# Moving the PSUM copies of the router's transposes behind the scaling and norm work on ScalarE

## Chip, cores and metric

The kernel runs on one core of a Trainium2 chip. The metric is the device time of one execution in microseconds (us), lower is better.

## What is computed

One layer of a diffusion trunk: filters for a long convolution, an input projection, two kinds of attention, the Hyena convolution, an output projection with a gated residual, and a mixture of 16 experts whose tokens each expert picks by router scores. The change lies in the stage between the convolution and the experts:

```python
mix = concat([rmsnorm(a, out_g_attn), rmsnorm(y_h, out_g_hyena)]) @ w_out
x = x + g1 * mix
h2 = rmsnorm(x, norm2_g) * (1.0 + sc2) + sh2
aff = softmax(h2 @ w_router)          # 16 experts; the experts then choose rows by aff
```

## The kernel before

The program is a series of phases with a barrier of all engines between them. Within a phase every engine has its own hand-written instruction list, and semaphores order them. An engine never passes an instruction that waits.

The phase in question is `mix_and_route` (tiles named `mix_...`, with some of the buffers named `carry_...`). The 1280 rows are treated as NTT = 10 tiles of 128 rows. All four engines loop over `t`, and the work on a tile is spread over several passes of the loop:

- TensorE, from `t` = 2 on: `transposes(t-3)` (8 transposes of tile t-3's `h2` by a matmul with the identity into banks 4 and 5, L2194), then the output projection of tile `t` in two halves, b = 0 and 1, of 24 matmuls with 512 columns each (L2182 to L2184), then `logits(t-3)` (16 matmuls of 16 columns in the trace, L2203). `logits(q)` waits for `s_hT` 2q+2, that is, for both copies described next.
- ScalarE: two copies of banks 4 and 5 into SBUF (`wraw[:, 1, :]`, L2087, each raises `s_hT`) for tile t-3; `a_scaled(t)` (two scalings from PSUM into `tb`, L2062, each after its half of the projection); `norm(t-1)` (the sum of squares, L2068, and a square root, L2070, which waits for VectorE's reciprocal L2154).
- VectorE: for tile `t` two sums into `tb` (L2141) and a product (L2148); for tile t-1 six small operations for 1/rms (L2153 to L2159) and the scaled row (L2163); for tile t-3 a copy of the logits to SBUF (L2168).
- GpSimd: adds x to tile `t` (L2033), then the shift to tile t-1 (L2037), which completes `h2`.
- SyncE issues the loads of x and the stores of x and `h2`.

The transposes of tile q also wait for `h2` of tile q, and for the copies of tile q-1, which free their banks. In the last three passes (t = 10, 11, 12) there is no projection left, only transposes, copies and logits of tiles 7, 8 and 9. What limits TensorE's wait at the logits is one line of it:

```python
def logits(q):
    pe.wait_ge(s_hT, 2 * q + 2)
```

Of the kernel before, what the change touches and what calls it, by code (L numbers as in the profile page):

```python
# [33 lines left out]
NTT = T // 128  # L34
# [1897 lines left out]
def mix_and_route(nc, a, g, carry):  # L1932
# [4 lines left out]
    with Phase(nc, "mix") as ph:  # L1937
# [36 lines left out]
        def mixed(k):  # L1974
            return carry.at(k) if k < 4 else y[:, k - 4, :]
# [6 lines left out]
        def unit_bank(n, part):  # L1982
            return bank[2 * (n if n < START else n % 2) + part]
# [11 lines left out]
        @block.sync  # L1995
        def _(sp):
            for f in (2, 3):
                sp.dma_start(carry.at(f), g["MIXT"][f * 128:(f + 1) * 128, :]).then_inc(s_at, 16)
            for c in range(2):
                sp.dma_start(wraw[:, c, :], a["w_out"][4 + c]).then_inc(s_w[c], 16)  # L2000
            sp.dma_start(sst[:], g["SS"]).then_inc(s_ssa, 16)
            row(sp, 0, 1, s_g1)
            for c in range(2):
                sp.wait_ge(s_wl, c + 1)
                sp.dma_start(wraw[:, c, :], a["w_out"][6 + c]).then_inc(s_w[c], 16)
            sp.dma_start(wr[:], a["w_router"]).then_inc(s_wrl, 16)
            sp.wait_ge(s_ml, 4)
            for t in range(2):
                sp.dma_start(xb[t], a["x"][t * 128:(t + 1) * 128, :]).then_inc(s_x[t], 16)
            sp.wait_ge(s_ml, 8)  # L2010
            sp.wait_ge(s_dgr, NTT)
            for n, c in ((1, 1), (2, 1), (0, 0), (1, 0), (2, 0)):
                row(sp, n, c, s_row)
            for t in range(NTT):
                if t >= 2:
                    sp.wait_ge(s_x1st[t % 2], 16 * (t // 2))
                    sp.wait_ge(s_h, t - 1)
                    sp.wait_ge(s_ss, t - 1)
                    sp.dma_start(xb[t % 2], a["x"][t * 128:(t + 1) * 128, :]).then_inc(s_x[t % 2], 16)
                if t:  # L2020
                    store(sp, t - 1)
            store(sp, NTT - 1)
            for b in range(2):
                sp.wait_ge(s_x1st[b], 16 * (NTT // 2))
            for b in range(3):
                sp.wait_ge(s_h2st[b], 16 * ((NTT + 2 - b) // 3))
# [18 lines left out]
        @block.scalar  # L2045
        def _(act):
            def m_high(k):
                if k in (2, 3):
                    act.wait_ge(s_at, 32)
                act.activation(mh[:, k, :], mixed(k), ACT.Copy).then_inc(s_mh, 1)  # L2050

            def w_high(c):
                act.wait_ge(s_w[c % 2], 16 * (c // 2 + 1))
                act.activation(wh2[:, c, :], wraw[:, c % 2, :], ACT.Copy, scale=g["gains"][:, 20 + c:21 + c]).then_inc(s_wh, 1)

            def a_scaled(t):
                for b in range(2):
                    n = 2 * t + b
                    act.wait_ge(s_unit, n + 1)
                    if b == 0 and t:  # L2060
                        act.wait_ge(s_x1, t)
                    act.activation(tb[:, b * 512:b * 512 + 512], unit_bank(n, 0)[:], ACT.Copy, scale=d2[:, t:t + 1]).then_inc(s_ta, 1)  # L2062

            def norm(t):
                act.wait_ge(s_x1, t + 1)
                if t:
                    act.wait_ge(s_ss, t)
                act.activation(squares[:], xb[t % 2], ACT.Square, accum_out=ss[:, t:t + 1]).then_inc(s_ss, 1)  # L2068
                act.wait_ge(s_rt, 2 * t + 1)
                act.activation(root[:, t:t + 1], r2[:, t:t + 1], ACT.Sqrt).then_inc(s_rt, 1)  # L2070

            for k in range(4):
                m_high(k)
            for c in range(4):
                w_high(c)
                m_high(4 + c)
            act.wait_ge(s_r, 1)
            act.activation(root2[:], q2[:], ACT.Sqrt).then_inc(s_root, 1)
            act.wait_ge(s_steps, 6)
            for t in range(NTT + LAG):  # L2080
                q = t - LAG
                if q >= 0:
                    for b in range(2):
                        act.wait_ge(s_tr, 2 * q + b + 1)
                        if q:
                            act.wait_ge(s_lg, q)
                        act.activation(wraw[:, 1, b * 512:b * 512 + 512], bank[4 + b][:], ACT.Copy).then_inc(s_hT, 1)  # L2087
                if t < NTT:
                    a_scaled(t)
                if 1 <= t <= NTT:  # L2090
                    norm(t - 1)
            act.wait_ge(s_lm, 1)
            for q in range(NTT):
                ins = act.activation(aff[:, q, :], lg[:, q, :], ACT.Exp, bias=lm[:, q:q + 1], accum_out=lsum[:, q:q + 1])
            ins.then_inc(s_ex, 1)
# [832 lines left out]
```

## Time and profile before

| what | value |
|---|---|
| median of 3 runs | 3615.59 us (3607.1 to 3615.65) |
| profiled execution | 3615.59 us, its span 3613.8 us |
| TensorE busy | 3365.0 us, 93% of the span |
| VectorE, ScalarE, GpSimd busy | 65%, 53%, 24% |
| mean granted TensorE clock | 0.961 of 2.4 GHz |

The span runs from the first to the last instruction of the profiled execution; some 1.8 us of its time lie around it. Busy shares are means over all phases, so they don't say what bounds one phase.

### The profile page before, as it was taken

To read this page: it belongs to the slowest core of one execution; us is meant where nothing else is said; L and a number is where in the kernel's file an instruction comes from. 1 tells how busy PE (TensorE), PEld (TensorE's weight loads), DVE (VectorE), ACT (ScalarE), POOL (GpSimd) and SP (SyncE) were. 2 spreads that over 40 slices of the span, in tenths; PEclk is the share of its full clock that TensorE was granted. 3 is DMA by queue.
4 is the path that set the end of the run, shared out by engine and by line. 5 is a ranking of instruction groups with operands and counts; after the bars stand their busy time and mean duration, and the time that the engine had idled before them with its cause. 6 is when DMAs were issued, how large, how long until landed. Compare 5 with 4: busy or idle time off the path is not lost.

```text
span 3613.8 us, 59248 instructions
## 1 busy us (share of the span) xinstructions
PE 3365.0 (93%) x23327; PEld 3135.2 (87%) x23327; DVE 2362.5 (65%) x3103; ACT 1918.2 (53%) x3180; POOL 877.7 (24%) x1126
## 2 busy tenths in 40 slices
PE   4878999899899948999999999999999999999997
PEld 2545788788787838999999999999999999999997
DVE  6765323177665566777777776776776777776776
ACT  2223322156312225666666676676676676666675
POOL 1330100011441313232132132132232232232231
PEclk8979999999999968999999999999999999999998
DMA  3545342253775337888788788888888888888895
GB/s 137 181 172 196 105 129 79 91 144 121 269 240 201 113 116 227 262 266 261 256 266 262 257 263 261 262 258 262 262 259 263 261 256 264 261 258 258 259 308 184
DMA packets 223953, 790.60 MB, mean 219 GB/s; under 512 B 28365, under 2 KB 32857, under 8 KB 219452
## 3 DMA queue, kind: packets, MB, share of 16 engines
q1 hardware_dynamic: 205356, 721.17, 60.5%
q0 software_dynamic: 18320, 65.65, 6.4%
q8 instruction: 185, 3.03, 0.3%
q14 instruction: 92, 0.75, 0.1%
HBM read 729.46 MB, written 57.26 MB: 218 GB/s over the span
## 4 chain that ended last, share of the span: by engine, by line
PE 60%; DVE 2%; ACT 0%; issue 0%; POOL 0%; DMA 0%; ACTq 0%; DVEq 0%; POOLq 0%
PE exp_ps L2706 27%; PE exp_py L2706 14%; PE exp_ps L2708 10%; PE exp_py L2708 5%; PE exp_ps L2705 2%; PE exp_ps L2689 1%; DVE exp_lo L126 0%; PE exp_py L2705 0%; PE exp_pr L2698 0%; PE exp_pp L2699 0%; DVE exp_idx L2279 0%; DVE exp_affT L2281 0%; DVE exp_val L2278 0%; DVE exp_xb L2623 0%; DMA exp_xp<-hidden_rows,exp_next_q 0%
## 5 line engine op out<-in xcount | busy, mean ns | idle before, releaser
L2706 PE MATMUL exp_ps<-exp_xt,exp_hi 128*128 128x320 f32 x5632 | 1444.8, 342 | 2.5 <-DVE exp_xt L2588 1.3
L126 DVE TENSOR_TENSOR exp_lo<-exp_raw,exp_hi 128x1024 fp32r<-128x1024 f32 x1056 | 1369.2, 1329 | 81.3 <-ACT exp_hi L122 78.5
L122 ACT ACTIVATE exp_hi<-exp_raw 128x1024 fp32r<-128x1024 f32 x1056 | 1116.4, 1058 | 429.9 <-PE exp_py L2708 231.4
L2708 PE MATMUL exp_ps<-exp_xt,exp_lo 128*128 128x160 f32 x4928 | 1163.5, 236 | 0.0
L2706 PEld LDWEIGHTS exp_ps<-exp_xt,exp_hi 128*128 128x128 f32 x5632 | 1009.8, 189 | 3.9 <-DVE exp_xt L2588 1.7
L2708 PEld LDWEIGHTS exp_ps<-exp_xt,exp_lo 128*128 128x128 f32 x4928 | 940.8, 191 | 0.0
L2706 PE MATMUL exp_py<-exp_hid,exp_hi 128*128 128x320 f32 x2816 | 757.6, 350 | 0.0
L2708 PE MATMUL exp_py<-exp_hid,exp_lo 128*128 128x160 f32 x2688 | 634.3, 236 | 0.0
L2457 POOL TENSOR_TENSOR exp_hd<-exp_sl,exp_s 128x160 f32<-128x160 f32 x352 | 284.9, 810 | 1023.7 <-ACT exp_sl L2556 1023.7
L2706 PEld LDWEIGHTS exp_py<-exp_hid,exp_hi 128*128 128x128 f32 x2816 | 528.6, 188 | 1.3
L2708 PEld LDWEIGHTS exp_py<-exp_hid,exp_lo 128*128 128x128 f32 x2688 | 514.0, 191 | 0.0
L2660 DVE TENSOR_TENSOR exp_s<-exp_ps,exp_cpy 128x320 f32<-128x320 f32 x352 | 172.7, 490 | 386.8 <-ACT exp_cpy L2561 386.8
L2459 POOL TENSOR_TENSOR exp_hid<-exp_hd,exp_hid 128x160 fp32r<-128x160 f32 x352 | 201.5, 572 | 351.8 <-ACT exp_hid L2552 351.8
L2561 ACT ACTIVATE exp_cpy<-exp_ps 128x320 f32<-128x320 f32 x352 | 153.3, 435 | 213.2 <-PE exp_ps L2706 211.7
L2705 PE MATMUL exp_ps<-exp_xt,exp_lo 128*128 128x160 f32 x704 | 193.2, 274 | 0.0
L503 PE MATMUL proj_bank<-proj_hh,proj_hi 128*128 128x512 f32 (+1 forms) x480 | 170.6, 355 | 2.0 <-DVE proj_lo L126 2.0
L504 PE MATMUL proj_bank<-proj_hl,proj_hi 128*128 128x512 f32 (+1 forms) x480 | 170.7, 356 | 0.0
L505 PE MATMUL proj_bank<-proj_hh,proj_lo 128*128 128x512 f32 (+1 forms) x480 | 170.4, 355 | 0.0
L362 ACT ACTIVATE proj_xr<-proj_bank 128x256 f32<-128x256 f32 (+1 forms) x44 | 19.9, 461 | 225.6 <-PE proj_bank L505 225.6
L2593 DVE SCALAR_TENSOR_TENSOR exp_ye<-exp_py,g_mod,exp_cy 128x128 f32<-128x128 f32 x128 | 44.8, 350 | 139.4 <-ACT exp_cy L2498 139.2
L2705 PEld LDWEIGHTS exp_ps<-exp_xt,exp_lo 128*128 128x128 f32 x704 | 131.8, 187 | 0.0
L2552 ACT ACTIVATE exp_hid<-exp_hd 128x160 fp32r<-128x160 f32 x352 | 113.0, 321 | 31.1 <-POOL exp_hd L2457 31.1
(416 smaller groups left out, 4474.4 us busy)
## 6 DMA issues: line engine op xcount, KB each, us to landing
exp_raw<-in_w SPq DMA_DIRECT2D x1056, 512.0 KB, 4.6
hy_table<-in_basis_s POOLq DMA_DIRECT2D x64, 512.0 KB, 5.3
carry_tiles<-in_w_ada SPq DMA_DIRECT2D x24, 1024.0 KB, 5.5
proj_raw<-in_w_in SPq DMA_DIRECT2D x24, 512.0 KB
filt_raw<-in_kbasis_s SPq DMA_DIRECT2D x18, 512.0 KB
spectrum_s<-filt_spec SPq DMA_DIRECT2D x34, 256.0 KB, 2.1
carry_flex<-spectrum_s SPq DMA_DIRECT2D x16, 512.0 KB, 3.8
features<-proj_xr SPq DMA_DIRECT2D x12, 512.0 KB, 3.0
```

What stands on the lines that cost most here:

```text
L122: act.activation(self.hi[:, c % self.ns, :], self.raw[:, c % self.nr, :], ACT.Copy).then_inc(self.hi_done, 1)
L126: dve.tensor_tensor(self.lo[:, c % self.ns, :], self.raw[:, c % self.nr, :], self.hi[:, c % self.ns, :].bitcast(F32), ALU.subtract).then_i ...
L503: pe.matmul(out, whi, hh[:, k, c0:c0 + w], start=(k == 0), stop=False)
L504: pe.matmul(out, whi, hl[:, k, c0:c0 + w], start=False, stop=False)
L505: mm = pe.matmul(out, wlo, hh[:, k, c0:c0 + w], start=False, stop=(k == KT - 1))
L2457: pool.tensor_tensor(hd[:, b], sl[:, b], s13[:, b, 1], ALU.mult).then_inc(s_hd, 1)
L2459: pool.tensor_tensor(hid[:, j, CAP:2 * CAP], hd[:, b], hid[:, j, 0:CAP].bitcast(F32), ALU.subtract).then_inc(s_hid, 1)
L2561: act.activation(cpy[:, j % 2], ps[:, 2 * (j % 2):2 * (j % 2) + 2, CAP:2 * CAP], ACT.Copy).then_inc(s_cp, 1)
L2660: dve.tensor_tensor(s13[:, j % 2], ps[:, 2 * (j % 2):2 * (j % 2) + 2, 0:CAP], cpy[:, j % 2], ALU.add).then_inc(s_add, 1)
L2705: pe.matmul(out[:, 0:CAP], wl, rhs[:, 0:CAP], start=False, stop=False)
L2706: mm = pe.matmul(out[:, 0:2 * CAP], wh, rhs, start=first, stop=last)
L2708: mm = pe.matmul(out[:, 0:CAP], wl, rhs[:, 0:CAP], start=False, stop=False)
```

## The change

On ScalarE, the two copies of tile t-3 are issued at the end of pass `t`, behind `a_scaled(t)` and `norm(t-1)`, and no longer at its start. No instruction is added or removed, no wait is changed, and no other engine's list is touched.

```diff
@@ scalar, in mix_and_route
             for t in range(NTT + LAG):
+                if t < NTT:
+                    a_scaled(t)
+                if 1 <= t <= NTT:
+                    norm(t - 1)
                 q = t - LAG
                 if q >= 0:
                     for b in range(2):
@@
                         if q:
                             act.wait_ge(s_lg, q)
                         act.activation(wraw[:, 1, b * 512:b * 512 + 512], bank[4 + b][:], ACT.Copy).then_inc(s_hT, 1)
-                if t < NTT:
-                    a_scaled(t)
-                if 1 <= t <= NTT:
-                    norm(t - 1)
             act.wait_ge(s_lm, 1)
```

## Rows read from the trace of the kernel before

**Rows 1.** The page: busy time by engine; TensorE's busy tenths in 40 slices.
```profile
PE 3365.0 (93%) x23327; PEld 3135.2 (87%) x23327; DVE 2362.5 (65%) x3103; ACT 1918.2 (53%) x3180; POOL 877.7 (24%) x1126
...
PE   4878999899899948999999999999999999999997
```

**Rows 2.** Stretches: us, busy of each engine, granted clock, DMA share, GB/s.
```profile
1192.00:1286.00 94.00, 94.00 (x498) 80.52 (x497) 47.58 (x76) 25.67 (x50) 33.48 (x14) 1.00 0.38 120
...
1292.00:1304.00 12.00, 8.67 (x39) 7.76 (x38) 5.05 (x11) 2.72 (x7) 4.68 (x2) 0.50 0.33 131
```

**Rows 3.** Timeline of TensorE, one full pass: start, duration, instruction, idle before.
```profile
1204.12 1.85 PE L2203 MATMUL mix_bank<-mix_wr,mix_wraw 128*128 128x16 f32 x16
1205.82 1.07 PE L2194 MATMUL mix_bank<-g_ident,carry_flex 128*128 128x128 f32 x8
...
1217.41 0.39 PE L2184 MATMUL mix_bank<-mix_wh,mix_ml 128*128 128x512 f32 x1
1217.64 1.85 PE L2203 MATMUL mix_bank<-mix_wr,mix_wraw 128*128 128x16 f32 x16
```

**Rows 4.** Timeline of ScalarE in the same pass.
```profile
1204.31 0.69 ACT L2062 ACTIVATE carry_flex<-mix_bank,mix_d 128x512 f32<-128x512 f32 x1 [4.75 <-PE mix_bank L2184]
1204.90 1.05 ACT L2068 ACTIVATE mix_squares<-carry_flex 128x1024 f32<-128x1024 f32 x1
...
1207.34 0.20 ACT L2070 ACTIVATE mix_root<-mix_r 128x1 f32<-128x1 f32 x1 [1.30 <-DVE mix_r L2154]
1207.45 1.06 ACT L2087 ACTIVATE mix_wraw<-mix_bank 128x512 f32<-128x512 f32 x2
1212.40 0.69 ACT L2062 ACTIVATE carry_flex<-mix_bank,mix_d 128x512 f32<-128x512 f32 x1 [3.89 <-PE mix_bank L2184]
```

**Rows 5.** Timeline of TensorE at the phase's end.
```profile
1286.98 1.07 PE L2194 MATMUL mix_bank<-g_ident,carry_flex 128*128 128x128 f32 x8
1289.73 3.59 PE L2203 MATMUL mix_bank<-mix_wr,mix_wraw 128*128 128x16 f32 x16 [1.68 <-ACT mix_wraw L2087]
1295.38 1.97 PE L2194 MATMUL mix_bank<-g_ident,mix_wraw 128*128 128x128 f32 x8 [2.06 <-POOL mix_wraw L2037]
1298.04 3.60 PE L2203 MATMUL mix_bank<-mix_wr,mix_wraw 128*128 128x16 f32 x16 [0.69 <-ACT mix_wraw L2087]
1301.47 1.95 PE L2194 MATMUL mix_bank<-g_ident,carry_flex 128*128 128x128 f32 x8
```

**Rows 6.** Timeline of ScalarE at the phase's end.
```profile
1285.47 0.69 ACT L2062 ACTIVATE carry_flex<-mix_bank,mix_d 128x512 f32<-128x512 f32 x1 [4.75 <-PE mix_bank L2184]
...
1288.61 1.06 ACT L2087 ACTIVATE mix_wraw<-mix_bank 128x512 f32<-128x512 f32 x2
```

**Rows 7.** Timeline of TensorE behind an earlier wait in this phase.
```profile
1179.56 0.76 PE L2182 MATMUL mix_bank<-carry_wide,mix_mh 128*128 128x512 f32 x1 [5.73 <-DVE carry_flex L2141]
...
1183.11 0.46 PE L2184 MATMUL mix_bank<-carry_wide,mix_ml 128*128 128x512 f32 x1
1183.41 0.39 PE L2182 MATMUL mix_bank<-carry_wide,mix_mh 128*128 128x512 f32 x1
1183.64 0.40 PE L2183 MATMUL mix_bank<-carry_wide,mix_mh 128*128 128x512 f32 x1
```

**Rows 8.** Timeline of TensorE where the experts begin, after long waits.
```profile
1372.36 0.63 PE L2706 MATMUL exp_ps<-exp_xt,exp_hi 128*128 128x320 f32 x1 [1.31 <-DVE exp_xt L2588]
...
1376.76 0.55 PE L2706 MATMUL exp_ps<-exp_xt,exp_hi 128*128 128x320 f32 x1
...
1377.24 0.55 PE L2706 MATMUL exp_ps<-exp_xt,exp_hi 128*128 128x320 f32 x1
...
1377.72 0.39 PE L2706 MATMUL exp_ps<-exp_xt,exp_hi 128*128 128x320 f32 x1
...
1378.01 0.35 PE L2706 MATMUL exp_ps<-exp_xt,exp_hi 128*128 128x320 f32 x1
1378.20 0.24 PE L2708 MATMUL exp_ps<-exp_xt,exp_lo 128*128 128x160 f32 x1
1378.27 0.34 PE L2706 MATMUL exp_ps<-exp_xt,exp_hi 128*128 128x320 f32 x1
```

**Rows 9.** Waits of ScalarE, 1192 to 1290 us: total, times, longest.
```profile
ACT carry_flex L2062 <- PE mix_bank L2184: 63.5, 15, 4.8
```

**Rows 10.** Timeline of VectorE and GpSimd at the phase's end.
```profile
1292.83 0.17 DVE L2168 COPY mix_lg<-mix_bank 128x16 f32<-128x16 f32 x1
...
1292.99 2.34 POOL L2037 TENSOR_TENSOR mix_wraw<-mix_wraw,carry_tiles 128x1024 f32<-128x1024 f32 x1 [1.99 <-DVE mix_wraw L2163]
```

## Prediction, made before the changed kernel ran

> **What bounds the kernel now.** I read the page first: TensorE is busy 93% of the span, and its slices are nearly full everywhere except where phases meet [rows 1]. Most of that is the experts' phase, which the change doesn't touch, so the question is what happens in `mix_and_route`. The stretches show that from 1192 to 1286 us TensorE is busy for all 94 us at the full clock, 2.4 GHz [rows 2]. In that stretch nothing else sets the time. The timeline of TensorE gives the pass: logits begin at 1204.12 and again at 1217.64 us, 13.52 us apart, with no idle time noted: logits 1.70 (to 1205.82), then transposes and 48 projection matmuls [rows 3]. ScalarE in the same pass waits for TensorE: 4.75 us before the second scaling (1204.31), 3.89 us before the first one of the next tile (1212.40) [rows 4], and 63.5 us in 15 waits over the stretch [rows 9]. So ScalarE has time to spare, but where its instructions stand in the list decides when TensorE may go on.
>
> **The change part by part.** Nothing is added or removed. The same two copies, 1.06 us together [rows 4], move past four instructions of ScalarE's own list (two scalings, the squares, the root) and past their waits. No DMA is issued from that list; SyncE's and GpSimd's lists stand as they were.
>
> Where the copies stood: for pass t they followed the root of norm(t-2) (1207.34) and preceded the scaling at 1212.40 [rows 4]. So they ran under the projection matmuls, and the logits, last in TensorE's pass, never waited for them. That cover is now gone. In the new order the copies of pass t come after the second scaling of pass t, which itself needs the last projection matmul of that pass. TensorE's next instructions are logits(t-3), which need the copies. TensorE can't pass them, so it stands still while ScalarE does the second scaling, the squares, the root (with its 1.30 us wait for VectorE) and the copies.
>
> The price of that is in the rows. From the second scaling to the end of that same sequence of ScalarE instructions: 1204.31 to 1207.45 + 1.06 = 1208.51 [rows 4]. The logits start 0.06 us after the copies (1288.61 + 1.06 = 1289.67 against 1289.73) [rows 5, 6]. Their start was 1204.12 [rows 3]. So the stall is 1208.57 - 1204.12 = 4.45 us. The trace of before holds the new sequence once, at the end, where pass 10 has no scaling: scaling 1285.47, logits(7) 1289.73 [rows 5, 6], the same 4.26 us.
>
> Behind each stall the clock matters. After 5.73 us of idle the matmuls of 512 columns went at 1.2 GHz until 1183.41; nine of them took 3.85 us, where at 0.23 us each (1183.41 to 1183.64) they take 2.04: 1.8 us lost [rows 7]. After only 1.68 us of idle behind logits and transposes the clock was also low: 3.43 us for a set of logits (1298.04 to 1301.47) instead of 1.70, and transposes of 1.95 instead of 1.07 [rows 3, 5], and that alternation never lifted it (granted 0.50 from 1292 to 1304) [rows 2]. A stall of 4.45 us lies between the two, so I take the clock as low in every pass. The logits then cost 1.73 more, the transposes 0.88 more. The projection behind them starts slow too. Its loss is bounded by nothing, if the clock has risen by then, by 1.8 [rows 7], and by the experts' start: 5.36 us slow (1372.36 to 1377.72), with 0.48 us from one 320-column matmul to the next (1376.76 to 1377.24) instead of 0.26 (1378.01 to 1378.27), so 5.36 x 0.22 / 0.48 = 2.5 us [rows 8]. I take 2.15, the middle of the two measured ones, because light work that doesn't lift the clock goes ahead here as well. Sum for the clock: 4.76 us a pass, with 2.6 and 5.1 as its ends, and 0 if the clock holds.
>
> On that point the Trainium skill, "TensorE: Matmul & The Clock Gate", section "HAM oscillation", has a rule that speaks against this change: a loop in which TensorE waits in each pass pays for the lowered clock in each pass, not once. By that rule the sum is the one below; without it it would be some 27 us.
>
> Passes 3 to 8 have logits behind a projection and a projection after them: 6 x (4.45 + 4.76) = 55.3 us. Pass 9 opens the tail. Counted from its second scaling, transposes(8) used to start at 1295.38 - 1285.47 = 9.91 us, held there by GpSimd (1292.99 + 2.34 = 1295.33) [rows 5, 6, 10]. Now logits(6) start at 4.26 and take 3.43, transposes(7) with their copies 2.66 (1295.38 to 1298.04), logits(7) 3.43: transposes(8) at 13.78, 3.87 us later. From there the sequence is the same. VectorE's copy of the logits (1292.83, so 7.36 after the scaling) [rows 10] comes to wait for logits(6), which end at 7.7; that half microsecond lies beside the transposes. Later h2 of tile 9 is late by as much, but logits(7) and (8) cover it.
>
> Nothing is won in exchange. The first scaling of a tile can't start earlier, since TensorE releases it, and the wait there (3.89 us) only grows by the 1.06 us of copies that leave. Everything later, the barrier, the experts' choice and the experts, shifts by the sum. Sum: 55.3 + 3.9 = 59.2 us on the profiled execution's 3615.6 us, which is also the median of the runs shown: 3674.8 us, 1.6% slower.
>
> **The rivals.**
>
> - *The stalls come, the clock holds.* For it: logits and transposes in each pass of before don't lower the clock (1.00 over 94 us) [rows 2]. Against it: it fell after 5.73 us, and at 1.68 us behind light work [rows 5, 7]. Time: 6 x 4.45 = 26.7; in the tail logits(6) and (7) at 1.70 give transposes(8) at about 4.26 + 1.70 + 3.1 + 1.70 = 10.8 against 9.91, so 0.9 more (3.1 as squares and root of tile 9 stand in the way of the copies there; worked out from the 7.36 of [rows 10]). 3643 us.
> - *The other side: the copies stood in the way of the scalings.* If ScalarE's list were what TensorE's banks wait for, then taking 1.06 us of copies from ahead of the first scaling would give up to 7 x 1.06 = 7.4 us: 3608 us. It decides once ScalarE's idle time before that scaling is zero. It is 3.89 us [rows 4], and TensorE notes no idle time in the pass [rows 3].
> - *Hidden anyway, no change.* That needs 4.45 us of other work on TensorE between the last projection matmul and the logits. Its list has none there; 3616 us.
>
> **How the numbers follow.** Stall with low clock 0.86, stall with the clock held 0.08, no change 0.03, faster 0.03. The predicted time is the first case: 3675 us. Its own ends: with 2.6 us of clock a pass 6 x 7.05 + 3.9 = 46, 3662 us; with 5.1, 61, 3677 us. To the upper end I add one projection that stays slow 1 us longer in each pass, 6 us: 3683. The runs of before reach 8 us under their median, so the lower end is 3654, and I take it a little further towards the held clock: 3650 to 3684. A change of 0.3%, 11 us, is about what a measurement of this kernel can tell from none. Slower by more 0.94, within 0.03, faster 0.03.
>
> **What would show it.** In the changed trace logits of passes 3 to 9 must show 4.4 us of idle ahead of them, released by the copies (L2087), seven times; the copies must start 3.1 us after the second scaling; the pass must be about 22.7 us long instead of 13.52; the granted clock of the stretch must fall from 1.00 to some 0.75 (an estimate: about 10 us of work and part of the stall at 0.5 in each 22.7); the phase before and the experts after must keep their lengths. I am wrong if logits follow the projection without a gap, if transposes behind the stall still take 1.07 us, or if the phases after it, not this one, changed in length.

## The result and the profile after

The changed kernel takes 3668.4 us (median of 4, 3663.9 to 3671.7) against 3614.9 us: ratio 1.0152, 95% interval 1.0135 to 1.0170, 53.5 us slower. The forecast was 3675 us with a range of 3650 to 3684.

Its profiled execution has a span of 3674.6 us. The phases ahead of this one end 7.3 us later in it than in the profile of before (first projection matmul behind the opening wait at 1186.89 instead of 1179.56 us [rows 7]). The change doesn't reach those phases: in the eight traces of this case that leave that wait as it is, the same matmul starts anywhere from 1168.47 to 1186.89 us. The profiled execution, at 3676.4 us, is also longer than the timed runs. So I measure the stage from within: from the transposes of tile 0 to the first matmul of the experts' phase. Before, on the timeline of TensorE:

```profile
1192.29 1.04 PE L2194 MATMUL mix_bank<-g_ident,carry_flex 128*128 128x128 f32 x8
...
1314.34 2.29 PE L2258 MATMUL exp_ps<-g_ident,g_aff 128*16 128x128 f32 x10 [6.64 <-PEq L65]
```

After:

```profile
1200.54 1.04 PE L2194 MATMUL mix_bank<-g_ident,carry_flex 128*128 128x128 f32 x8
...
1375.04 2.29 PE L2258 MATMUL exp_ps<-g_ident,g_aff 128*16 128x128 f32 x10 [6.64 <-PEq L65]
```

That is 122.05 us before and 174.50 after: 52.4 us more, nearly all of the 53.5. The waits of TensorE in the changed stage have a line that was 1.7 us, once, up to 1290 us before:

```profile
PE mix_bank L2203 <- ACT mix_wraw L2091: 32.1, 10, 4.3
```

That is the total, the number and the longest of the waits of logits for the copies (now line 2091): ten, seven of them 4.29 us long and three of 0.69 in the tail. The timeline of ScalarE in pass 3 shows why, to be read against [rows 4]:

```profile
1207.12 0.69 ACT L2062 ACTIVATE carry_flex<-mix_bank,mix_d 128x512 f32<-128x512 f32 x1 [3.15 <-PE mix_bank L2184]
1212.56 0.69 ACT L2062 ACTIVATE carry_flex<-mix_bank,mix_d 128x512 f32<-128x512 f32 x1 [4.75 <-PE mix_bank L2184]
1213.14 1.05 ACT L2068 ACTIVATE mix_squares<-carry_flex 128x1024 f32<-128x1024 f32 x1
...
1215.58 0.20 ACT L2070 ACTIVATE mix_root<-mix_r 128x1 f32<-128x1 f32 x1 [1.30 <-DVE mix_r L2154]
1215.69 1.06 ACT L2091 ACTIVATE mix_wraw<-mix_bank 128x512 f32<-128x512 f32 x2
1228.27 0.69 ACT L2062 ACTIVATE carry_flex<-mix_bank,mix_d 128x512 f32<-128x512 f32 x1 [11.51 <-PE mix_bank L2184]
```

The sequence and its durations are the old ones; what is new is that the copies end at 1216.75, just ahead of the logits at 1216.81, and that ScalarE then idles 11.51 us. The logits start 4.25 us behind the second scaling (1212.56), where they had started 0.19 ahead of it (1204.12 against 1204.31 in [rows 3, 4]): 4.44 us late. TensorE in passes 3 and 4:

```profile
1216.81 3.60 PE L2203 MATMUL mix_bank<-mix_wr,mix_wraw 128*128 128x16 f32 x16 [4.29 <-ACT mix_wraw L2091]
1220.24 1.95 PE L2194 MATMUL mix_bank<-g_ident,carry_flex 128*128 128x128 f32 x8
1221.84 0.78 PE L2182 MATMUL mix_bank<-carry_wide,mix_mh 128*128 128x512 f32 x1
...
1223.27 0.40 PE L2182 MATMUL mix_bank<-carry_wide,mix_mh 128*128 128x512 f32 x1
...
1237.96 3.60 PE L2203 MATMUL mix_bank<-mix_wr,mix_wraw 128*128 128x16 f32 x16 [4.29 <-ACT mix_wraw L2091]
1241.40 1.95 PE L2194 MATMUL mix_bank<-g_ident,mix_wraw 128*128 128x128 f32 x8
1243.00 0.78 PE L2182 MATMUL mix_bank<-carry_wide,mix_mh 128*128 128x512 f32 x1
...
1246.98 0.49 PE L2182 MATMUL mix_bank<-carry_wide,mix_mh 128*128 128x512 f32 x1
1247.31 0.39 PE L2183 MATMUL mix_bank<-carry_wide,mix_mh 128*128 128x512 f32 x1
```

Behind the stalls the logits take 3.4 us (3.04 and 3.11 in two of the seven passes) instead of the 1.70 of [rows 3], and the transposes hold the projection off for 1.60 us instead of 0.82. The projection's first matmuls stay slow too, until 1223.27 in pass 3 and about 1247 in pass 4. The granted clock over these passes (columns as in [rows 2]) has fallen from 1.00 to 0.82:

```profile
1216.00:1346.60 130.60, 104.05 (x432) 88.61 (x433) 41.73 (x66) 22.28 (x44) 29.60 (x13) 0.82 0.24 74
```

The end of the stage, to be read against [rows 5]:

```profile
1346.60 3.60 PE L2203 MATMUL mix_bank<-mix_wr,mix_wraw 128*128 128x16 f32 x16 [4.29 <-ACT mix_wraw L2091]
1350.04 1.95 PE L2194 MATMUL mix_bank<-g_ident,carry_flex 128*128 128x128 f32 x8
1352.67 3.59 PE L2203 MATMUL mix_bank<-mix_wr,mix_wraw 128*128 128x16 f32 x16 [0.69 <-ACT mix_wraw L2091]
1356.10 1.95 PE L2194 MATMUL mix_bank<-g_ident,mix_wraw 128*128 128x128 f32 x8
```

### The profile page after: what moved, and what is told of

It is laid out like the page before. It is cut to its first block, busy times and chain, and to the rows that moved or that the text cites. A ratio compares the mean times of both kernels' runs of the same rounds, so it can differ in the third digit from the quotient of the medians.

```text
span 3674.6 us, 59248 instructions
## 1 busy us (share of the span) xinstructions
PE 3395.5 (92%) x23327; PEld 3159.8 (86%) x23327; DVE 2363.2 (64%) x3103; ACT 1918.5 (52%) x3180; POOL 875.3 (24%) x1126
## 4 chain that ended last, share of the span: by engine, by line
PE 59%; DVE 2%; ACT 0%; issue 0%; POOL 0%; DMA 0%; ACTq 0%; DVEq 0%; POOLq 0%
PE exp_ps L2706 27%; PE exp_py L2706 14%; PE exp_ps L2708 10%; PE exp_py L2708 5%; PE exp_ps L2705 2%; PE exp_ps L2689 1%; DVE exp_lo L126 0%; PE exp_py L2705 0%; PE exp_pr L2698 0%; PE exp_pp L2699 0%; DVE exp_idx L2279 0%; DVE exp_affT L2281 0%; DVE exp_val L2278 0%; DMA exp_xp<-hidden_rows,exp_next_q 0%; DVE exp_xb L2623 0%
```

## The experiments

Times of each run are set against runs of the kernel before on the same chip; the kernel before itself spread over 19 to 21 us in the first two sets of them and 12 us in the last. The stage measure above is the finer one (122.05 us before), though it comes from one execution of each kernel. The two starts on TensorE's timeline that it is worked out from stand behind it.

| run | time, us | before, us | ratio (95%) | stage, us | against before |
|---|---|---|---|---|---|
| changed kernel | 3668.4 | 3614.9 | 1.0152 (1.0135 to 1.0170) | 174.50 (1200.54 to 1375.04) | +52.4 |
| copies between the halves | 3612.1 | 3616.2 | 0.9992 (0.9978 to 1.0006) | 121.65 (1186.31 to 1307.96) | -0.4 |
| copies before the norm | 3639.4 | 3616.2 | 1.0076 (1.0052 to 1.0101) | 143.72 (1182.00 to 1325.72) | +21.7 |
| stall filled with matmuls | 3641.9 | 3616.2 | 1.0084 (1.0058 to 1.0109) | 150.14 (1187.26 to 1337.40) | +28.1 |
| three late passes | 3638.9 | 3616.2 | 1.0074 (1.0045 to 1.0103) | 145.94 (1182.93 to 1328.87) | +23.9 |
| logits later | 3616.3 | 3615.3 | 1.0007 (0.9993 to 1.0021) | see there | +3.8 |
| tail filled | 3611.8 | 3615.3 | 0.9987 (0.9973 to 1.0001) | 118.04 (1187.30 to 1305.34) | -4.0 |
| head and tail filled | 3609.3 | 3613.9 | 0.9986 (0.9976 to 0.9997) | see there | -5.6 |

**Copies between the two halves.** Is it the order "scaling before copies" that costs, or the loss of the projection half above the copies?

```diff
+                if t < NTT:
+                    a_scaled(t, 0, 1)
                 q = t - LAG
                 if q >= 0:
                     ...
                 if t < NTT:
-                    a_scaled(t)
+                    a_scaled(t, 1, 2)
```

> The copies of tile t-3 stand between the two scalings of tile t, so they still run under the second half of the projection. Theory (the loss is the cover that the copies lost): no idle time on TensorE ahead of the logits in passes 3 to 9, clock of the stretch 1.00, time within 0.3% of 3615. Rival (it is the order of scalings before copies as such, which delays the banks): a good part of the 53 us stays, 3630 us or more.

Measured 3612.1 us, no change. The loop's waits at the logits are gone, and the stretch from 1186.31 to 1281.00 us is busy throughout at the full clock:

```profile
1186.31:1281.00 94.69, 94.69 (x506) 81.42 (x505) 48.32 (x78) 26.68 (x52) 33.52 (x14) 1.00 0.38 123
```

ScalarE's copies in this run, between the logits at 1198.08 and 1211.61 us:

```profile
1206.95 1.08 ACT L2089 ACTIVATE mix_wraw<-mix_bank 128x512 f32<-128x512 f32 x2
```

They start 8.87 us behind the logits of the pass before, where they had started 3.33 behind (1207.45 against 1204.12 in [rows 3, 4]). The rival falls: the copies may come behind a scaling, and 5.5 us later than before, as long as half a projection still lies over them.

**Copies before the norm.** This shortens the stall by what the norm holds.

```diff
                 if t < NTT:
                     a_scaled(t)
-                if 1 <= t <= NTT:
-                    norm(t - 1)
                 q = t - LAG
                 if q >= 0:
                     ...
+                if 1 <= t <= NTT:
+                    norm(t - 1)
```

> The copies of tile t-3 stand behind both scalings but ahead of the squares and the root. Theory: stall of 4.45 - 2.55 = 1.9 us in each of 7 passes, since squares, wait and root (1204.90 to 1207.45 in the trace of before) no longer lie ahead of the copies; 7 x 1.9 = 13 us with the clock kept, 3628 us; if the clock falls behind this short wait as it does behind the long one (3.65 us a pass in the changed kernel), 35 to 39 us, 3650 to 3654. Rival (the stall doesn't follow from what lies ahead of the copies): about 3668 us.

Timeline of TensorE in passes 3 and 4:

```profile
1195.68 1.96 PE L2203 MATMUL mix_bank<-mix_wr,mix_wraw 128*128 128x16 f32 x16 [1.75 <-ACT mix_wraw L2089]
1197.49 1.63 PE L2194 MATMUL mix_bank<-g_ident,carry_flex 128*128 128x128 f32 x8
1198.78 0.77 PE L2182 MATMUL mix_bank<-carry_wide,mix_mh 128*128 128x512 f32 x1
...
1201.38 0.40 PE L2182 MATMUL mix_bank<-carry_wide,mix_mh 128*128 128x512 f32 x1
...
1212.84 1.96 PE L2203 MATMUL mix_bank<-mix_wr,mix_wraw 128*128 128x16 f32 x16 [1.75 <-ACT mix_wraw L2089]
```

The timeline notes 1.75 us of idle; counted from the second scaling (1193.97) the logits are 1.9 us late, as the theory said from the norm's 2.55, and the rival of about 3668 us falls. The time came out between my two values, 13 us and 35 to 39: the stage is 21.7 us longer. The six passes from 1195.68 to 1298.67 are 17.17 us each, 3.64 over the 13.53 of before, of which about 1.9 is the stall and 1.7 the clock. So even this short wait lowers the clock in each pass, but later (in the first five passes the logits still take only 1.8 us) and for less: over 1182 to 1300 us the granted clock is 0.91. To take the price of the long wait for the short one was too coarse; 1.7 us stand against the 3.65 worked out below for the long one.

**The stall filled with work.** This takes the lowered clock away and leaves the delay.

```diff
+            def fill(q, count):
+                if q >= 2:
+                    pe.wait_ge(s_lgc, q - 1)
+                for x in range(count):
+                    pe.matmul(bank[6 + q % 2][:], mh[:, 0, 0:128], w_part(0, 0, 0), start=True, stop=True)
@@
                 if t >= LAG:
+                    if t < NTT:
+                        fill(t - LAG, 19)
                     logits(t - LAG)
```

> The changed kernel, with 19 matmuls of 512 columns (19 x 0.227 = 4.3 us) put on TensorE ahead of the logits of passes 3 to 9, into the bank of those logits, whose result is overwritten. Theory (a pass pays 4.45 us of stall and on average 3.65 us of lowered clock behind it): the place of the wait is taken by work, the granted clock stays 1.00, each pass is 13.5 + 4.5 = 18.0 us; 7 x 4.45 = 31 at most, 3642 to 3646 us. Rival (the 3.65 us are a wait on another engine, and not the clock): 3668 us, as without the extra matmuls.

The timeline of pass 3 and the stretch over all passes:

```profile
1199.03 4.47 PE L2190 MATMUL mix_bank<-carry_wide,mix_mh 128*128 128x512 f32 x19
1203.49 1.96 PE L2209 MATMUL mix_bank<-mix_wr,mix_wraw 128*128 128x16 f32 x16
1205.29 0.96 PE L2200 MATMUL mix_bank<-g_ident,carry_flex 128*128 128x128 f32 x7
```
```profile
1187.26:1316.00 128.74, 127.71 (x646) 106.57 (x644) 54.05 (x89) 28.94 (x58) 36.83 (x16) 1.00 0.28 92
```

The clock stays at 1.00, and a pass takes (1312.09 - 1203.49) / 6 = 18.10 us, 4.57 over before. The stage is 28.1 us longer, against 52.4 with the wait left idle. Useless matmuls bring back 24.4 us: that is the clock's part, measured by itself. 21.2 of it lie in the six passes (6 x (21.63 - 18.10), 21.63 us being a pass of the changed kernel) and the rest in the tail, where logits(6), transposes(7) and the next logits now run at or near full speed. The rival, another engine behind the rest of the loss, falls, since only TensorE's list was touched and the logits still start just behind ScalarE's copies (they end at 1203.44). The kernel remains 28 us slower than the one before: filling the wait pays back the clock, not the wait.

**Three late passes.** Does one stall slow the passes behind it too? `copies(q)` holds the two copies with their waits.

```diff
+                late = t in (3, 5, 7)
+                if not late:
+                    copies(t - LAG)
                 if t < NTT:
                     a_scaled(t)
                 if 1 <= t <= NTT:
                     norm(t - 1)
+                if late:
+                    copies(t - LAG)
```

> The new order in passes 3, 5 and 7 alone, the old one in all others. Theory (each late pass pays by itself, 8.1 us): 3 x 8.1 = 24 us, 3639 us; the passes between them 13.5 us. Rival (one stall sets off a state in which the following passes are slow too, by the clock or by late tiles): clearly more than 24 us, up to 40.

The stage is 23.9 us longer, 8.0 us for each late pass, as forecast (24). The starts of the logits in passes 7, 8 and 9 are on the timeline:

```profile
1268.53 1.68 PE L2210 MATMUL mix_bank<-mix_wr,mix_wraw 128*128 128x16 f32 x7 [4.29 <-ACT mix_wraw L2079]
...
1286.48 1.85 PE L2210 MATMUL mix_bank<-mix_wr,mix_wraw 128*128 128x16 f32 x16
...
1300.00 1.85 PE L2210 MATMUL mix_bank<-mix_wr,mix_wraw 128*128 128x16 f32 x16
```

From the stalled logits to the next ones it takes 17.95 us, which holds the slow stretch; the pass after that is 13.52 again. The cost is local to each pass. The clock's part, what a stalled pass takes from its logits to the next ones beyond 13.53 us, is 3.3, 3.0 and 4.4 us behind the three.

**Logits later.** ScalarE's order as in the changed kernel, but TensorE takes logits and transposes behind the first half of the next projection. VectorE's copy of the logits moves by one tile with them (not shown here).

```diff
-            for t in range(START // 2, NTT + LAG):
-                if t >= LAG:
-                    transposes(t - LAG)
+            for t in range(START // 2, NTT + LAG + 1):
                 for b in range(2):
                     ...
-                if t >= LAG:
-                    logits(t - LAG)
+                    if b == 0 and t > LAG:
+                        logits(t - LAG - 1)
+                    if b == 0 and LAG <= t < NTT + LAG:
+                        transposes(t - LAG)
```

> The changed order on ScalarE, and on TensorE logits and transposes moved behind the first half of the next tile's projection (logits one tile later, VectorE's copy of them too, one more pass at the end). Theory (what counts is that TensorE has work between its last projection matmul of tile t and the logits that need the copies): 5.4 us of projection cover the 4.45 us, no idle time in passes 4 to 9, clock 1.00; the tail is some 4 us longer; 3616 to 3622 us. Rival (late copies cost by their place on ScalarE whatever TensorE does): 3640 us or more.

3616.3 us, the time of before, with the very order on ScalarE that cost 53 us. The loop has no wait left, and the tail has one long one:

```profile
1219.83 1.85 PE L2203 MATMUL mix_bank<-mix_wr,mix_wraw 128*128 128x16 f32 x16
...
1286.47 3.60 PE L2203 MATMUL mix_bank<-mix_wr,mix_wraw 128*128 128x16 f32 x16 [4.29 <-ACT mix_wraw L2091]
```

The transposes of tile 0 have moved here, so this stage is counted from the first projection matmul behind the opening wait: 1176.36 to 1314.91 = 138.55 us, against 134.78 (1179.56 to 1314.34) before: 3.8 more, the tail.

**Tail filled, then head and tail filled.** Since idle time on TensorE costs its clock too, the waits that the kernel before has in this stage are worth filling: those of [rows 5], and the 5.73 us of [rows 7]. `fill` is the function above; the first run has the tail's part of the diff alone.

```diff
+            pe.wait_ge(s_ta, 1)
+            pe.wait_ge(s_tu, 1)
+            for x in range(23):
+                pe.matmul(bank[0][:], mh[:, 0, 0:128], w_part(0, 0, 0), start=True, stop=True)
             for t in range(START // 2, NTT + LAG):
+                if t == NTT + 1:
+                    fill(t - LAG, 9)
                 if t >= LAG:
                     transposes(t - LAG)
+                if t >= NTT:
+                    fill(t - LAG, 8 if t == NTT else 3)
```

> The kernel before with extra matmuls of 512 columns, results overwritten, in TensorE's waits of the last three passes (8 behind the transposes of tile 7, 9 ahead and 3 behind those of tile 8, 3 behind those of tile 9). Theory (after the projection ends the clock falls because of those waits and light work, and costs 1.7 us for each set of logits and 0.9 for each set of transposes): clock 1.00 until the logits of tile 9, the phase ends 4 to 6 us sooner, 3609 to 3611 us. Rival (the light work lowers the clock anyway, or the extra matmuls push the chain back): the same as before or up to 3 us slower.

> The kernel before with the extra matmuls of the last three passes and 23 more (23 x 0.227 = 5.2 us) in the 5.73 us wait at the phase's start, results overwritten. Theory (a wait on TensorE costs its length and then the lowered clock, and work in the wait keeps the clock): the nine slow matmuls behind that wait get back 1.8 us, with the 4.0 us that the filled tail gave by its trace the phase is 5.8 us shorter; some 3609 us against 3615. Rival (the clock falls behind the first wait even so, or the pass that follows is set by ScalarE and VectorE): no more than the filled tail's 4.0 us.

The tail with work in it, first run:

```profile
1282.79 2.09 PE L2190 MATMUL mix_bank<-carry_wide,mix_mh 128*128 128x512 f32 x8
1284.72 1.95 PE L2209 MATMUL mix_bank<-mix_wr,mix_wraw 128*128 128x16 f32 x16
1287.70 3.81 PE L2190 MATMUL mix_bank<-carry_wide,mix_mh 128*128 128x512 f32 x9 [1.02 <-DVE mix_lg L2168]
1291.34 1.03 PE L2200 MATMUL mix_bank<-g_ident,mix_wraw 128*128 128x128 f32 x8
...
1296.74 1.96 PE L2209 MATMUL mix_bank<-mix_wr,mix_wraw 128*128 128x16 f32 x16
```

The logits take 1.8 us here, and the stage is 4.0 us shorter. The forecast of a full clock throughout failed at one place: `fill` waits for VectorE (1.02 us), and the clock falls for most of its nine matmuls (granted 0.56 from 1287.70 to 1291.34 us): the transposes start 3.64 us after the first of them instead of 9 x 0.227 = 2.04. GpSimd had the input of the transposes ready at 1290.00, so the extra matmuls held the transposes up by 1.3 us. The interval of the whole time (0.9973 to 1.0001) can't tell this from no change. With the head filled as well the time is just clear of noise: 0.9986 (0.9976 to 0.9997), 4.6 us by the medians. Timeline of the head:

```profile
1168.95 5.39 PE L2233 MATMUL mix_bank<-carry_wide,mix_mh 128*128 128x512 f32 x23
...
1174.90 0.47 PE L2182 MATMUL mix_bank<-carry_wide,mix_mh 128*128 128x512 f32 x1 [0.56 <-DVE carry_flex L2141]
...
1185.91 1.04 PE L2200 MATMUL mix_bank<-g_ident,carry_flex 128*128 128x128 f32 x8
```

From that first projection to the transposes it takes 11.01 us instead of 12.73; to the experts' first matmul (1304.06) 129.16 instead of 134.78, 5.6 less, where 5.8 was expected. This version is 0.14% faster than the kernel before.

## Why the prediction was right, and which term was off

**The cover that the copies lose.** Right. Seven waits of 4.29 us stand where none stood, which leaves nothing of the two rivals without a stall, and both ways of giving a cover back (half a projection over the copies, or half a projection ahead of the logits) bring the old time back, but for the 3.8 us of tail in the second.

**The stall of 4.45 us.** Right: the logits are 4.44 us late. The timeline notes 4.29 of idle because it models the matmuls' ends; filled with matmuls a pass is 4.57 longer, 0.1 of which are the logits (1.80 us instead of 1.70).

**The clock falls in every pass.** Right; the rival with the clock held would have been 3643 us, and that is where the run with the stall filled came out (3641.9). The rule of the Trainium skill ("TensorE: Matmul & The Clock Gate", section "HAM oscillation"), that a loop with a wait in each pass pays for the clock in each pass, agrees with the traces here: three late passes cost 8.0 us each, and with all of them late a pass is 8.1 us longer.

**The clock's price of 4.76 us a pass.** This is the term that was mis-sized. The logits of passes 3 and 9 are (1346.60 - 1216.81) / 6 = 21.63 us a pass apart; less 13.53 and 4.45 this leaves 3.65 (the forecast was a pass of about 22.7 us and a granted clock of some 0.75, where 0.82 was measured). The logits gave 1.6 on average (1.73 forecast), since in two of seven passes the clock fell only after they had begun; the transposes 0.78 (0.88). The projection behind them gave the rest, 3.65 - 1.6 - 0.8 = 1.25, not 2.15. It is 0.7 in pass 3 (1221.84 to 1223.27: three intervals in 1.43 us, 0.68 at 0.227 each) and about 2 in pass 4 (1243.00 to 1246.98). I had taken slow stretches from places where the projection came straight out of an idle time; here some 5 us of logits and transposes go ahead, and the clock rises 1.4 to 4.0 us into the projection in all six passes. I had argued that this light work doesn't count because it never lifted the clock in the tail; the rise came sooner behind it than I took from the two rows. The 3.85 us of [rows 7] are also one value out of a spread: behind the same wait of 5.73 us the projection stays slow for 3.55 to 6.38 us in the eight traces that have it. Whether the light work or the shorter wait brings the rise forward no run here separates. Over six passes the term was too large by 6 x 1.1 = 6.7 us.

**The tail.** Right: transposes(8) start 1356.10 - 1342.35 = 13.75 us after the second scaling of pass 9, 13.78 forecast.

```profile
1342.35 0.69 ACT L2062 ACTIVATE carry_flex<-mix_bank,mix_d 128x512 f32<-128x512 f32 x1 [4.75 <-PE mix_bank L2184]
```

VectorE's copy did come to wait for the logits, by 0.44 to 0.83 us in passes 3 to 9, and nothing followed from it.

**The rest.** The stretch between the opening wait and the first transposes became 0.9 us longer in this profile (13.65 against 12.73), with no instruction of TensorE in it changed; the slow matmuls at its start lasted 5.68 us instead of 3.85. That isn't the change's doing: in the other five runs that leave it as it is the stretch takes 12.67 to 13.88 us. The forecast less the mis-sized term is 59.2 - 6.7 = 52.5, and the stage took 52.4 more. The 53.5 us between the medians agree with this, but their interval runs from 49 to 61 us and can't confirm a single microsecond. From the experts' first matmul to the end of the span it is 2299.5 us before and 2299.6 after, so that phase kept its length.

## What to carry to other kernels

An instruction of a helper engine that has idle time is not free to move: ask what the engine that sets the time does between the instruction's trigger and its consumer, and keep that cover in place. A stall that is repeated in a loop of matmuls costs its own length and then the clock: in this case 3.65 us more each time for one of 4.45 us, and 1.7 for one of 1.9. Price it from what runs behind it. Where the wait can't be avoided, matmuls whose result is thrown away can be worth having: they gave back 24 of 52 us here, and some 5 us (0.14%) in the kernel that had been the faster one. Taking the wait away gave back all of it.

## What was not expected of the hardware

A wait of 1.75 us was enough to lower the clock in every one of seven passes when 2.6 us of logits and transposes followed it, while the same logits and transposes without a wait never did (1.00 over 94 us [rows 2]). With the tail filled, 1.02 us of idle behind one set of logits was enough. And behind stalls of equal length the clock rose after a different number of projection matmuls (3 in pass 3, 9 in pass 4), so the clock's price of one stall differs by more than a microsecond from the next: 3.2, 4.4, 3.4, 3.2, 4.5 and 3.3 us in passes 3 to 8. Only a mean over several is fit for a sum. Behind the short stalls of the run with the copies before the norm it was 1.7 us in each of the six (passes of 17.14 to 17.18 us).
